# Gate rows of an mLSTM block spread over the partitions by a DMA instead of by matmuls

### What does this kernel compute?

```python
d_log = b_cum[..., :, None] - b_cum[..., None, :] + li[..., None, :]
d_log = jnp.where(causal, d_log, -jnp.inf)
inter_log = b_cum + m_prev[..., None]
m_t = jnp.maximum(inter_log, jnp.max(d_log, axis=-1))
scores = jnp.einsum('bhcld,bhcjd->bhclj', qc, kc) * jnp.exp(d_log - m_t[..., None])
w_inter = jnp.exp(inter_log - m_t)
num = jnp.einsum('bhclj,bhcje->bhcle', scores, vc) + w_inter[..., None] * jnp.einsum(
    'bhced,bhcld->bhcle', c_prev, qc)
```

### What does the change do?

The selector and its matmuls are dropped. Once per block, ScalarE's queue stores `rows[3]` (4 x 512 values) to DRAM and loads it back, 8 KB for each of the 128 partitions, into `row3`. The tile `row3` lies over the two `x2` tiles, which are joined for it; the rows kept there (`rows[0]` to `rows[3]`) are overwritten by the load, so `rows[2]`, which is read later, moves to the place of `rows[7]`, and the load waits for the readers of the others. VectorE's mask addition and ScalarE's exponential read `row3` instead of `RB`. TensorE's wait for `yT_ready` moves from the scores to the transposes into `RB`. ScalarE waits for the load ahead of the first chunk's key scaling, VectorE ahead of its first mask addition.

```diff
--- before.py
+++ after.py
@@ -65,6 +65,7 @@
     x2_d = nc.dram_tensor("x2_rows", (S + CAP, D), F32, kind="Internal").ap()
     wt_d = nc.dram_tensor("w_out_sums", (3, P, KT // 2 * 512), F32, kind="Internal").ap()
     wv_d = nc.dram_tensor("w_v_sums", (4, P, KT // 2 * WC), F32, kind="Internal").ap()
+    row3_d = nc.dram_tensor("gate_rows", (H * TB,), F32, kind="Internal").ap()
     over_d = nc.dram_tensor("over_slots", (OVMAX * CAP + P, 2), F32, kind="Internal").ap()
 
     with ExitStack() as ctx:
@@ -106,7 +107,6 @@
         cneg = sb("cneg", [P, P])
         upper = sb("upper", [P, P])
         ones = sb("ones", [P, P])
-        sel = sb("sel", [H, H, P])
         cmask = sb("cmask", [H, TB])
 
 
@@ -140,11 +140,14 @@
         den = sb("den", [P, 2, H])
         yn = sb("yn", [P, DM])
         xres = [sb(f"xres{i}", [P, D]) for i in range(2)]
-        x2 = [sb(f"x2_{i}", [P, D]) for i in range(2)]
+        x2_pair = sb("x2", [P, 2, D])
+        x2 = [x2_pair[:, i, :] for i in range(2)]
         hn2 = [sb(f"hn2_{i}", [P, D]) for i in range(2)]
 
 
         rows = [buf[0:H, j * TB:(j + 1) * TB] for buf in (*x2, *hn2) for j in range(2)]
+        rows[2] = rows[7]
+        row3 = x2_pair[:].rearrange("p i (h t) -> p (i h) t", t=TB)
         hn2T = sb("hn2T", [P, KT, P])
         lg = sb("lg", [P, CT, NR])
 
@@ -439,6 +442,8 @@
                 sp.wait_ge(S_("w_out_sums_stored"), 64)
                 sp.wait_ge(S_("qw_ready"), (b + 1) * CT)
                 own_instruction(sp)
+                sp.wait_ge(S_("scores_done"), (b + 1) * CT)
+                own_instruction(sp)
                 for n, i in enumerate((1, 2)):
                     sp.dma_start(wsum_out[i].rearrange("p k n -> p (k n)"), wt_d[n]).then_inc(S_(f"w_out_sum_loaded{i}"), 16)
                 sp.wait_ge(S_("part_done"), part_end(b, NS - 2, 3))
@@ -735,11 +740,8 @@
                     else:
 
                         pe.wait_ge(S_("probs_ready"), q)
-                        pe.wait_ge(S_("yT_ready"), q)
                     for h in range(H):
                         mm = pe.matmul(SC[:, h * P:(h + 1) * P], kT[:, h, cs], qT[:, h, cs], start=True, stop=True)
-                    for h in range(H):
-                        mm = pe.matmul(RB[:, h * P:(h + 1) * P], sel[:, h, :], rows[3][:, cs], start=True, stop=True)
                     mm.then_inc(S_("scores_done"), 1)
                     conv_products(c, 0)
 
@@ -766,6 +768,8 @@
                     conv_products(c, 1)
 
                     pe.wait_ge(S_("yn_ready"), q + 1)
+                    if c > 0:
+                        pe.wait_ge(S_("yT_ready"), q)
                     for h in range(H):
                         mm = pe.transpose(RB[:, h * P:(h + 1) * P], yn[:, h * P:(h + 1) * P], ident[:])
                     mm.then_inc(S_("ynT_done"), 1)
@@ -936,12 +940,18 @@
                 act.activation(rows[6][:, :], rows[5][:, :], ACT.Ln, bias=1.0).then_inc(S_("soft_step"), 1)
 
                 act.wait_ge(S_("rows_m_ready"), b + 1)
+                act.dma_start(row3_d.rearrange("(h t) -> h t", h=H), rows[3][:, :]).then_inc(S_("row_stored"), 16)
                 act.activation(rows[6][:, :], rows[1][:, :], ACT.Exp, scale=-1.0, bias=lnq[:]).then_inc(S_("rows_exp_ready"), 1)
                 act.wait_ge(S_("dm_ready"), b + 1)
                 act.activation(dm[:], dm[:], ACT.Exp).then_inc(S_("decay_ready"), 1)
                 act.wait_ge(S_("rows_w_ready"), b + 1)
+                act.wait_ge(S_("rows_exp_ready"), 2 * b + 1)
+                act.wait_ge(S_("row_stored"), 16 * (b + 1))
+                act.dma_start(x2_pair[:].rearrange("p i n -> p (i n)"), row3_d.partition_broadcast(P)
+                              ).then_inc(S_("row_spread"), 16)
                 act.activation(rows[5][:, :], rows[4][:, :], ACT.Exp).then_inc(S_("rows_exp_ready"), 1)
                 act.wait_ge(S_("cols_ready"), b + 1)
+                act.wait_ge(S_("row_spread"), 16 * (b + 1))
                 WCOL, ACOL, MCOL = CT * H, 0, 4 * CT * H
 
                 for c in range(CT):
@@ -956,7 +966,8 @@
                     act.wait_ge(S_("arg_ready"), q + 1)
                     for h in range(H):
                         o = MCOL + c * H + h
-                        i_ = act.activation(wint[:, h, :], RB[:, h * P:(h + 1) * P], ACT.Exp, bias=cols[:, o:o + 1])
+                        i_ = act.activation(wint[:, h, :], row3[:, h, c * P:(c + 1) * P], ACT.Exp,
+                                            bias=cols[:, o:o + 1])
                     i_.then_inc(S_("wint_ready"), 1)
                     for h in range(H):
                         o = ACOL + c * H + h
@@ -1064,7 +1075,6 @@
             pool.memset(ones[:], 1.0).then_inc(m, 1)
-            pool.memset(sel[:], 0.0).then_inc(m, 1)
...
@@ -1794,13 +1802,15 @@
                     q = b * CT + c
                     cs = slice(c * P, (c + 1) * P)
 
-                    dve.wait_ge(S_("scores_done"), q + 1)
-                    dve.tensor_tensor(arg[:], RB[:].rearrange("p (h t) -> p h t", h=H),
+                    if c == 0:
+                        dve.wait_ge(S_("row_spread"), 16 * (b + 1))
+                    dve.tensor_tensor(arg[:], row3[:, :, cs],
                                       cneg[:].unsqueeze(1).broadcast_to([P, H, P]), ALU.add
                                       ).then_inc(S_("arg_ready"), 1)
                     dve.wait_ge(S_("wint_ready"), q + 1)
                     dve.tensor_tensor(qw[:], qT[:, :, cs], wint[:], ALU.mult).then_inc(S_("qw_ready"), 1)
                     dve.wait_ge(S_("decays_ready"), q + 1)
+                    dve.wait_ge(S_("scores_done"), q + 1)
                     dve.tensor_tensor(arg[:], SC[:].rearrange("p (h t) -> p h t", h=H), arg[:], ALU.mult
                                       ).then_inc(S_("probs_ready"), 1)
                     at = RQ + 1 + 5 * c
```

More of the change, by code:

```diff
@@ L1074, in _ @@
             pool.memset(lnq[:], -math.log(QS)).then_inc(m, 1)
-            pool.wait_ge(m, 12)
+            pool.wait_ge(m, 11)
             pool.affine_select(out=ident[:], in_=ident[:], compare_op=ALU.not_equal, fill=1.0, base=0,
@@ L1082, in _ @@
                                pattern=[[1, P]], channel_multiplier=-1).then_inc(m, 1)
-            pool.affine_select(out=sel[:], in_=sel[:], compare_op=ALU.not_equal, fill=1.0, base=0,
-                               pattern=[[-1, H], [0, P]], channel_multiplier=1).then_inc(m, 1)
             pool.memset(cmask[:].rearrange("h (c t) -> h c t", c=CT)[:, :, 0:1], 0.0).then_inc(m, 1)
-            pool.wait_ge(m, 17)
+            pool.wait_ge(m, 15)
             pool.sem_inc(S_("masks_ready"), 1)
```

### What does the profiler show before the change?

The page is one execution under the profiler, slowest core; times in us unless marked ns, Lnnn a source line. Parts: engine busy times, 40 slices in busy tenths (PEclk is TensorE's granted clock), DMA queues, the critical chain, the costliest instruction groups (busy, mean ns, idle before and its releaser), DMA issues.

```text
span 2003.0 us, 30392 instructions
## 1 busy us (share of the span) xinstructions
PE 1941.4 (97%) x10954; PEld 1569.7 (78%) x10954; DVE 827.0 (41%) x1844; ACT 324.8 (16%) x757; POOL 611.2 (31%) x685
## 2 busy tenths in 40 slices
PE   6999999999999999999997999999999999999996
PEld 4888668888588885788865877788777888777884
DVE  3276565466653666527656222122222122222122
ACT  1011110121101111002201122111122111122120
POOL 5553212133030321303300233343333343333332
PEclk9999999999999999999997999999999999999998
DMA  3741522314322234222234688898888898888983
GB/s 148 288 174 65 229 106 85 112 68 165 140 96 86 94 142 174 85 83 98 66 145 178 247 312 320 329 343 323 321 314 318 339 338 321 321 316 315 348 331 120
DMA packets 82615, 420.81 MB, mean 210 GB/s; under 512 B 11283, under 2 KB 11540, under 8 KB 49888
## 3 DMA queue, kind: packets, MB, share of 16 engines
q1 hardware_dynamic: 50064, 310.31, 43.0%
q0 software_dynamic: 27712, 92.62, 11.8%
q10 hardware_dynamic: 4752, 16.80, 2.1%
HBM read 354.35 MB, written 65.34 MB: 210 GB/s over the span
## 4 chain that ended last, share of the span: by engine, by line
PE 95%; DVE 1%; issue 1%; DMA 1%; POOL 0%; ACT 0%; POOLq 0%; DVEq 0%; ACTq 0%; SPq 0%
PE ps_proj L547 24%; PE ps_proj L839 7%; PE ps_proj L841 7%; PE ps_proj L586 6%; PE ps_state L859 5%; PE ps_num L859 5%; PE ps_proj L574 5%; PE ps_scores L839 3%; PE ps_scores L841 3%; PE ps_rows L841 3%; PE ps_rows L839 3%; PE ps_num L864 3%; PE ps_scores L574 3%; PE ps_proj L603 3%; PE ps_state L631 2%; PE ps_state L603 1%
## 5 line engine op out<-in xcount | busy, mean ns | idle before, releaser
L839 PE MATMUL ps_proj<-hnT,wo 128*128 128x160 f32 x1024 | 226.6, 303 | 0.7 <-ACT hnT L1017 0.7
L841 PE MATMUL ps_proj<-hnT,wo 128*128 128x160 f32 x1024 | 223.2, 300 | 0.0
L839 PEld LDWEIGHTS ps_proj<-hnT,wo 128*128 128x128 f32 x1024 | 166.4, 190 | 13.9 <-issue 13.9
L841 PEld LDWEIGHTS ps_proj<-hnT,wo 128*128 128x128 f32 x1024 | 167.4, 191 | 0.0
L547 PE MATMUL ps_proj<-hnT,ww 128*128 128x256 f32 x640 | 154.4, 385 | 1.0 <-DVE hnT L1392 1.0
L2106 DVE TENSOR_TENSOR kT<-qT,ps_proj 128x160 f32<-128x160 f32 x64 | 17.7, 318 | 291.8 <-ACT qT L1029 291.8
L547 PEld LDWEIGHTS ps_proj<-hnT,ww 128*128 128x128 f32 x640 | 120.3, 192 | 21.0 <-issue 4.0
L586 PE MATMUL ps_proj<-ww,hnT 128*128 128x256 f32 (+1 forms) x512 | 113.7, 383 | 0.0
L839 PE MATMUL ps_scores<-hnT,wo 128*128 128x160 f32 x512 | 111.6, 300 | 0.0
L841 PE MATMUL ps_scores<-hnT,wo 128*128 128x160 f32 x512 | 111.4, 299 | 0.0
L839 PE MATMUL ps_rows<-hnT,wo 128*128 128x160 f32 x512 | 111.3, 299 | 0.0
(11 more groups left out here) (390 smaller groups left out, 3638.9 us busy)
## 6 DMA issues: line engine op xcount, KB each, us to landing
wo<-in_w_gu SPq DMA_DIRECT2D x128, 1024.0 KB, 7.6
ww<-in_w_slots SPq DMA_DIRECT2D x44, 1024.0 KB, 4.9
og<-in_w_dn SPq DMA_DIRECT2D x32, 1024.0 KB, 6.5
vx<-in_w_dn SPq DMA_DIRECT2D x32, 1024.0 KB, 8.9
xin<-in_x SPq DMA_DIRECT2D x16, 512.0 KB, 5.3
hnT<-in_xT SPq DMA_DIRECT2D x8, 1024.0 KB, 8.8
ww<-w_v_sums SPq DMA_DIRECT2D x16, 512.0 KB, 3.7
xres<-in_x SPq DMA_DIRECT2D x16, 512.0 KB, 6.7
```

What stands on the lines that cost most here:

```text
L839: pe.matmul(GU[m][:, 0:CAP], wo[:, kt, m * P:(m + 1) * P], xT[:, kt, :], start=(kt == 0), stop=(kt == KT - 1), skip_group_check=True)
L841: mm = pe.matmul(GU[m][:, CAP:2 * CAP], wo[:, kt, FF + m * P:FF + (m + 1) * P], xT[:, kt, :], start=False, stop=(kt == KT - 1), skip_group ...
```

### How long did it take before?

| | |
|---|---|
| time, median of 3 runs | 2010.42 us (2006.85 to 2010.51) |
| profiled execution, its own span | 2003.0 us |
| TensorE busy | 1941.4 us, 97% |
| VectorE, ScalarE, GpSimd busy | 827.0, 324.8, 611.2 us |
| share of TensorE in the chain that ended last | 95% |
| mean granted TensorE clock | 0.987 |
| TensorE's listed waits from 110 to 1010 us | 4.6 (VectorE), 3.4 (a DMA), 1.9 (issue) us |

### What happened to the run time?

New time over old: 0.9887, so faster.

| | before | after |
|---|---|---|
| time, median | 2008.63 us (2006.27 to 2010.51, 4 runs) | 1985.30 us (1983.71 to 1988.10, 4 runs) |
| profiled execution, its own span | 2003.0 us | 1983.4 us |
| TensorE busy | 1941.4 us, 97% | 1921.5 us, 97% |
| VectorE, ScalarE, GpSimd busy | 827.0, 324.8, 611.2 us | 832.1, 327.0, 615.7 us |
| mean granted TensorE clock | 0.987 | 0.987 |

The ratio is 0.9887, 95% interval 0.9875 to 0.9899: the kernel became faster by 23.3 us between the medians, where 15 were forecast. The two profiled executions differ by 19.6 us in their spans and by 19.9 us in TensorE's busy time.

A forecast was written before the change was run, and what follows sets the result against it. TensorE was taken to set the time where the change acts. From 2010.4 us, 17.3 us of selector passes came off and about 2 us lost to the load were added: 1995 us, range 1989 to 2003.

The forecast's parts named there:

- TensorE sets the time, and what leaves it is gained in full: Where the change acts, TensorE waited under 10 us from 110 to 1010 us, so removed passes shorten the kernel: 17.3 us.
- Removal frees 16 × 1.08 = 17.3 us: On TensorE, eight selector passes of 1.08 us leave each of 16 chunks, freeing 17.3 us, with nothing else added there.
- 7 to 12 us for the load, zero to 2 us lost per block, about 2 in all: Once per block, the 1 MB broadcast load takes 7 to 12 us, costing zero to 2 us; about 2 in the sum.
- A landing up to 10.6 us after the issue is free: Load issued about 655.3 us, landing before about 665.9, costs nothing: the first chunk's results are needed at about 670.8 us.
- The first block, named as the likeliest to lose: In the first block the DMA engines are full when the store begins, so the zero to 2 us loss is likeliest there.
- The wait for the store that ScalarE's queue carries there: ScalarE's queue waits for the store ahead of an exponential TensorE wants at 661 us, with over 5 us to spare.
- Loads as slow per byte as the slowest (30 us): Each 1 MB broadcast lands near 685 us, TensorE stands about 19 us in four blocks: about 2070 us; slower, chance 0.06.

### Why was the prediction wrong?

The direction and the mechanism held; the size did not. The forecast was 1995 us, 17.3 us gained on TensorE and about 2 lost to the load, with a range of 1989 to 2003; the kernel took 1985.3 us against 2008.6 before.

The main cause of the gain is that the selector matmuls left TensorE's stream, which had no slack there. Put back at their old place, with the wait for the bank's last reader ahead of the scores again and the load and its readers kept, they brought the time to 2007.0 us, against 2007.4 for the kernel before and 1986.2 for the changed one on the same chip. TensorE waited for that reader in none of the three.

- "TensorE sets the time, and what leaves it is gained in full": right. The chunks of 128 tokens came 21.72 us apart instead of 23.00, with no new wait of TensorE.
- "Removal frees 16 × 1.08 = 17.3 us": this term was mis-sized. It counted the eight selector passes alone. They contract over 4 partitions between passes that contract over 128, and the first projection pass behind them began only with its own weight load; the 32 passes of the projections behind them took 7.10 us where 32 such passes took 6.91 elsewhere. With these 0.19 us the group cost 1.27 us per chunk, and 1.28 by the distance of the chunks: 20.5 us for 16. Eight passes of full height in the same place cost 0.89 us, measured by the distance of the chunks, and 13.6 us in all. The 7.10 stood in the chain of the kernel before, directly behind the 1.08 that was used.
- "7 to 12 us for the load, zero to 2 us lost per block, about 2 in all": also mis-sized. The 1 MB load landed in 4.6 us in the median of the four blocks (4.5 to 4.7), near the 4.9 that 1 MB of plain weights took before. It was priced by two broadcast loads of half that size, of 6.0 and 7.0 us, which were issued 50 us into the run, one behind the other and beside other transfers. Nothing was lost.
- "A landing up to 10.6 us after the issue is free": right. With the load made twice in a row, landing 11.4 to 13.0 us after the first issue in three blocks, TensorE waited 0.85 to 2.9 us there, which puts the limit at 10.1 to 10.5.
- The first block, named as the likeliest to lose, lost nothing to the load either: the store and the load were done before its first chunk, and TensorE waited there only for a load of projection weights, 4.7 us against 3.4; its first scores came at 135.6 us in both kernels. The wait for the store that ScalarE's queue carries there held an exponential up by 2.1 us and TensorE by nothing, as forecast.
- "Loads as slow per byte as the slowest (30 us)": did not occur.

The two steps erred the same way, 3.2 us and 2 us: 15.3 us were forecast from the sum where 20.5 is what the chunks account for. Put right, they alone would have brought the sum to 2010.4 - 20.5 = 1989.9 us, still at the inner edge of the range. The rest is the base: the forecast took the median of three runs, 2010.4, where 23 runs gave 2007.4, and 2007.4 - 20.5 = 1986.9 us is near the 1986.2 and 1985.3 measured. The runs of either kernel spread over more than 8 us on that chip.

The first measurement, 23.3 us, lies above 20.5; taken again the difference was 21.2 us with an interval of 18.3 to 24.3. With the selector passes back and the load kept, the kernel stood between 1.4 us below and 2.2 us above the kernel before (95% interval), so the load and the readers' new source brought at most 1.4 us of their own. Whether a small part of the gain lies outside the chunks is not resolved by these runs.

### What carries over to other kernels?

Price what leaves a full TensorE stream by the distance between two marks on either side of it, or compare the group behind it with the same group elsewhere; the rows of the operation itself leave out what it does to its neighbour. Here matmuls of 4 partitions' height between full-height ones cost as many passes as full ones and 0.19 us more at each change of height, so a small spread by a selector is dearer than its arithmetic. The spread through DRAM was free here because its load was issued 15 us before the matmul that needs its result and could have landed up to 10.1 us after the issue at no cost. The time it takes has to be read off for the most loaded stretch: the same 1 MB took 4.6 us in one place and 8.2 in the next.

### What did the runs show of the hardware?

- A weight load was not hidden where the height of the matmuls changed between 4 and 128 partitions: 0.19 us in each direction, 0.38 us per group by the chain, and 0.39 by the distance of the chunks (23.00 against 22.61 us for the same number of passes and columns).
- A 1 MB load that repeats 8 KB of DRAM for 128 partitions took 4.5 to 4.7 us, no longer than 1 MB of projection weights from distinct addresses (4.8 us in the median in the same kernel). Beside another 1 MB load it took 8.23 us.
- After TensorE had stood 2.9 us, the mean granted clock was 0.59 over the next 4.2 us (most of them at 1.2 GHz) and 1.00 after them (2.4 GHz). The chunk became longer by 4.78 us, 1.9 more than the wait; 0.41 of 4.2 us, an estimate of 1.7, is the clock's part. After waits of 1.15 and 0.85 us in two other blocks the clock stayed at 1.00 and the chunk became longer by 1.39 and 1.08 us, so by hardly more than the wait.
- VectorE's mask addition took 690 to 692 ns with its rows in PSUM and 680 to 1756 ns (median 894) with them in SBUF, and ScalarE's exponential of the rows 368 and 386 ns in the median. Neither reached the path: TensorE waited for the finished scores in no block, and in the third they were ready 1.9 us before it wanted them.
